# A third Strassen pair in four merge blocks, and one subtraction of 2048 columns for the plain pairs between them

**Profiler page.** How to read it: one execution, slowest core, us unless ns; L and a number is a source line. 1 busy time by engine, 2 the same in 40 slices (tenths; PEclk the granted TensorE clock), 3 DMA queues, 4 the chain that set the end, 5 groups by cost and what they waited for, 6 DMA issues and landing times.

```text
span 1723.3 us, 25512 instructions
## 1 busy us (share of the span) xinstructions
PE 1717.2 (100%) x8652; PEld 1459.6 (85%) x8652; DVE 1306.4 (76%) x1805; ACT 987.8 (57%) x1329; POOL 9.9 (1%) x22
## 2 busy tenths in 40 slices
PE   9999999999999999999999999999999999999999
PEld 7888888888888888888888888888888888888887
DVE  6788876667788888887665667777777777799888
ACT  7765655657854444555654565555555555566454
POOL 0000000000000000000000000000000000000000
PEclk9999999999999999999999999999999999999999
DMA  8566565554456666666755456555555555665565
GB/s 326 185 173 183 171 170 174 173 174 149 159 181 196 198 196 205 207 195 221 291 193 186 147 171 192 182 192 189 186 190 186 189 189 186 203 203 188 199 210 178
DMA packets 90970, 331.06 MB, mean 192 GB/s; under 512 B 10224, under 2 KB 10480, under 8 KB 89872
## 3 DMA queue, kind: packets, MB, share of 16 engines
q1 hardware_dynamic: 89424, 321.96, 56.8%
q0 software_dynamic: 1472, 8.12, 2.6%
HBM read 326.83 MB, written 2.10 MB: 191 GB/s over the span
## 4 chain that ended last, share of the span: by engine, by line
PE 99%; DMA 0%; DVE 0%; SPq 0%; ACT 0%; issue 0%
PE ps L424 22%; PE ps L427 11%; PE ps L643 10%; PE ps L642 10%; PE ps L641 10%; PE ps L405 8%; PE ps L407 8%; PE ps L406 8%; PE ps L527 1%; PE ps L528 1%; PE ps L526 1%; PE ps L571 1%; PE ps L570 1%; PE ps L740 0%; PE ps L585 0%; PE ps L578 0%
## 5 line engine op out<-in xcount | busy, mean ns | idle before, releaser
L1493 DVE TENSOR_TENSOR w_lo<-w_raw,w_hi 128x1024 fp32r<-128x1024 f32 x486 | 589.7, 1223 | 307.4 <-ACT w_hi L914 306.4
L914 ACT ACTIVATE w_hi<-w_raw 128x1024 fp32r<-128x1024 f32 x486 | 507.8, 1056 | 370.4 <-PE ps L427 150.0
L424 PE MATMUL ps<-u,w_hi 128*128 128x512 f32 x1664 | 580.8, 395 | 0.0
L427 PE MATMUL ps<-u,w_lo 128*128 128x256 f32 x1664 | 461.8, 278 | 0.0
L424 PEld LDWEIGHTS ps<-u,w_hi 128*128 128x128 f32 x1664 | 312.1, 188 | 72.1
L427 PEld LDWEIGHTS ps<-u,w_lo 128*128 128x128 f32 x1664 | 312.7, 188 | 0.2
L405 PE MATMUL ps<-w_hi,u 128*128 128x512 f32 x416 | 166.1, 399 | 1.0 <-DVE w_lo L1525 1.0
L407 PE MATMUL ps<-w_hi,u 128*128 128x512 f32 x416 | 162.4, 390 | 0.0
L406 PE MATMUL ps<-w_lo,u 128*128 128x512 f32 x416 | 162.2, 390 | 0.0
L643 PE MATMUL ps<-w_hi,h_lo 128*128 128x512 f32 x256 | 99.6, 389 | 0.0
L405 PEld LDWEIGHTS ps<-w_hi,u 128*128 128x128 f32 x416 | 78.3, 188 | 17.1 <-DVE u L1520 1.4
(11 more groups left out here) (502 smaller groups left out, 2913.7 us busy)
## 6 DMA issues: line engine op xcount, KB each, us to landing
w_raw<-in_stream SPq DMA_DIRECT2D x600, 512.0 KB, 3.4
x_tok<-in_x SPq DMA_DIRECT2D x2, 1024.0 KB, 8.1
mem_raw<-in_mem_by_feature POOLq DMA_DIRECT2D x2, 1024.0 KB, 8.0
x_tok<-in_x POOLq DMA_DIRECT2D x2, 1024.0 KB, 8.9
mem_tok<-in_mem POOLq DMA_DIRECT2D x2, 1024.0 KB, 15.3
x_t<-in_x_t SPq DMA_DIRECT2D x7, 256.0 KB, 5.0
w_raw<-in_stream SPq DMA_DIRECT2D x4, 256.0 KB, 5.0
m_st<-ncm POOLq DMA_DIRECT2D x8, 128.0 KB, 6.4
```

Of the source, the lines that this page charges most:

```text
L424: pe.matmul(ps[:, bank + m, :], w_hi[:, s, lo:lo + P], act[:, kc, :, :].rearrange("p h t -> p (h t)"), start=(kc == 0), stop=False)
L427: mm = pe.matmul(ps[:, bank + m, T:2 * T], w_lo[:, s, lo:lo + P], act[:, kc, 0, :], start=False, stop=(kc == KC - 1))
L914: act.activation(w_hi[:, s, :], w_raw[:, s, :], ACT.Copy).then_inc(hi_made, 1)
L1493: TTo(w_lo[:, s, :], w_raw[:, s, :], w_hi[:, s, :].bitcast(F32), ALU.subtract).then_inc(lo_made, 1)
```

**Starting point.**

| | before |
|---|---|
| median of 3 runs | 1725.6 us |
| the profiled execution, its own time | 1725.04 us |
| its span, first to last instruction | 1723.3 us |
| granted TensorE clock, mean | 1.000 |
| TensorE busy | 1717.2 us (100%) |
| VectorE busy | 1306.4 us (76%) |
| ScalarE busy | 987.8 us (57%) |
| HBM read | 326.83 MB, 191 GB/s over the span |
| chain that ended last | TensorE 99% |

**Task.**

```python
u = rms_norm(x, g_mix)
z = u @ w_in                     # gate_a, gate_b are its last 2 x 2048 columns
y_a = mla_attention(...)
y_b = mlstm(...)
merged = sigmoid(gate_a) * (y_a @ p_a) + sigmoid(gate_b) * (y_b @ p_b)
x = x + merged @ w_out
...                              # cross attention, then the FFN
```

**Change tried.** Blocks 0 to 3 have three fast pairs, at positions 2, 4 and 6, where they had two, at 3 and 6. Blocks 4 to 6 keep two. With that the forms go from six to eight, two for each of blocks 0, 1 and 2 and one for block 3 being made while those blocks run (besides the very first). The low part of a form is now taken at the start of the next step, ahead of that step's other work; before it came behind it. In blocks 0 to 3 the low parts of the plain pairs at 3, 5 and 7 are made by one instruction of 2048 columns, where two of 1024 made them.

```diff
-MFAST = (3, 6)
-MSUMS = MBLOCKS * len(MFAST)
-MFORMS = 3 * len(MFAST)
+MFAST = ((2, 4, 6),) * 4 + ((3, 6),) * 3
+MFIRST = [sum(len(at) for at in MFAST[:b]) for b in range(MBLOCKS + 1)]
+MSUMS = MFIRST[MBLOCKS]
+MFORM = (0, 0, 3, 3, 6, 6, 6)
+MFORMS = 8
-FORM_AT = {(0, 2): 1, (1, 2): 2, (2, 2): 3, (3, 2): 4, (4, 2): 5}
+FORM_AT = {(0, 1): 1, (0, 3): 2, (1, 1): 3, (1, 3): 4, (2, 1): 5, (2, 3): 6, (3, 1): 7}
...
             for n in range(MBLOCKS * KPB):
                 b, p = n // KPB, n % KPB
-                if p == MFAST[-1]:
-                    act.wait_ge(sem("fast_done"), len(MFAST) * (b + 1))
+                if p == MFAST[b][-1]:
+                    act.wait_ge(sem("fast_done"), MFIRST[b + 1])
                     act.activation(um_sum[:, 0, :], ps[:, m_bank(b + 1, 0), :], ACT.Copy).then_inc(sem("extras_read"), 1)
+                if n == 0:
+                    merge_form_high(0)
                 if m_fast(n + 2) is not None:
                     fast_high(G_MERGE + 2 * (n + 2), m_fast(n + 2), um_sum, um_hi)
                 else:
                     split(Pos(G_MERGE), 2 * n)
                     split(Pos(G_MERGE), 2 * n + 1)
-                if n == 0:
-                    merge_form_high(0)
...
+            def pair_low(g):
+
+                s = g % SLOTS
+                raw, high, low = (pair_slots(w, s) for w in (w_raw, w_hi, w_lo))
+                dve.wait_ge(hi_made, g + 2)
+                TTo(low, raw, high.bitcast(F32), ALU.subtract).then_inc(lo_made, 2)
...
             merge_form_sums(0)
+            merge_form_low(0)
             for n in range(MBLOCKS * KPB):
                 b, p = n // KPB, n % KPB
+                if (b, p - 1) in FORM_AT:
+                    merge_form_low(FORM_AT[b, p - 1])
-                if p == MFAST[-1]:
+                if p == MFAST[b][-1]:
                     extra_sums(b, lambda c: m_bank(b + 1, c), um_sum)
                 if p == KPB - 1:
                     merge_main(b)
                 done = m_fast(n + 2)
                 if done is not None:
...
                     fast_sums(g, done, um_sum)
                     fast_lows(g, done, um_sum, um_hi, um_lo)
+                elif b < 4 and p in (1, 3, 5):
+                    pair_low(G_MERGE + 2 * (n + 2))
                 else:
                     split(Pos(G_MERGE), 2 * n)
                     split(Pos(G_MERGE), 2 * n + 1)
-                if n == 0:
-                    merge_form_low(0)
                 if (b, p) in FORM_AT:
                     merge_form_sums(FORM_AT[b, p])
-                if (b, p - 1) in FORM_AT:
-                    merge_form_low(FORM_AT[b, p - 1])
```

More of the change, by code:

```diff
@@ L269, in m_form @@
         def m_form(i):
-            return (nm_hi[:, i, :], nm_sum[:, i, :], nm_lo[:, i, :]) if i < 4 else (
-                nu_hi[:, i - 4, :], nu_sum[:, i - 4, :], nu_lo[:, i - 4, :])
+            return (nm_hi[:, i % 4, :], nm_sum[:, i % 4, :], nm_lo[:, i % 4, :]) if i < 6 else (
+                nu_hi[:, i - 6, :], nu_sum[:, i - 6, :], nu_lo[:, i - 6, :])
         def m_fast(n):
             b, p = n // KPB, n % KPB
-            return len(MFAST) * b + MFAST.index(p) if b < MBLOCKS and p in MFAST else None
+            return MFIRST[b] + MFAST[b].index(p) if b < MBLOCKS and p in MFAST[b] else None
         def pair_slots(w, s):
@@ L693, in merge_fast @@
             def merge_fast(b, p):
-                i = len(MFAST) * (b // 2 if b < 4 else 2) + MFAST.index(p)
+                i = MFORM[b] + MFAST[b].index(p)
                 hi, raw, lo = m_form(i)
@@ L699, in merge_fast @@
                           lambda part: (hi[:, part], lo[:, part]), lambda m: (um_hi[:, m, :], um_lo[:, m, :]),
-                          lambda c: m_bank(b, c), lambda c: m_bank(b + 1, c), p == MFAST[0], p == MFAST[-1])
+                          lambda c: m_bank(b, c), lambda c: m_bank(b + 1, c), p == MFAST[b][0], p == MFAST[b][-1])
             for b in range(MBLOCKS):
@@ L710, in _ @@
                         merged_T(0)
-                    if p == MFAST[0] and b:
+                    if p == MFAST[b][0] and b:
                         pe.wait_ge(sem("mg_parts"), b)
-                    if p == MFAST[0] and b == MBLOCKS - 1:
+                    if p == MFAST[b][0] and b == MBLOCKS - 1:
                         pe.wait_ge(sem("mg_lo"), 2)
-                    if p in MFAST:
+                    if p in MFAST[b]:
                         merge_fast(b, p)
@@ L1925, in merge_form_sums @@
             def merge_form_sums(i):
-                q = MFAST[i % 2]
-                act_t = (y_a, y_b, u)[i // 2]
+                act_t, b = ((y_a, 0), (y_b, 2), (u, 4))[i // 3]
+                q = MFAST[b][i - MFORM[b]]
                 hi, dst, lo = m_form(i)
@@ L1931, in merge_form_sums @@
                 early, late = slice(0, P), slice(P, T)
-                if i == 4:
+                if i in (4, 5):
+                    dve.wait_ge(sem("fast_done"), MFIRST[1] + i - 3)
+                if i == 6:
                     dve.wait_ge(w_used, G_MERGE + 4 * KPB)
@@ L1986, in _ @@
                     g = G_MERGE + 2 * (n + 2)
-                    if p + 2 == MFAST[0] and b:
+                    if p + 2 == MFAST[b][0] and b:
                         dve.wait_ge(sem("mg_parts"), b)
@@ L2324, in lay_out, with double @@
     p_a, p_b, w_out = (np.asarray(i[n])[0] for n in ("p_a", "p_b", "w_out"))
-    def double(w, n0, v, m0):
+    def double(b, w, n0, v, m0):
         both = np.concatenate([w[:, n0:n0 + BLK], v[:, m0:m0 + BLK]], 1)
@@ L2329, in double @@
             pair = both[2 * p * P:(2 * p + 2) * P].reshape(2, P, 1024).copy()
-            if p in MFAST:
+            if p in MFAST[b]:
                 pair[0] = np.roll(pair[0], BLK, axis=1)
             chunks.append(pair)
-    for w in (p_a, p_b):
-        for n in (0, 2):
-            double(w, n * BLK, w, (n + 1) * BLK)
+    for b in range(4):
+        w, n = (p_a, p_b)[b // 2], 2 * (b % 2)
+        double(b, w, n * BLK, w, (n + 1) * BLK)
     for n in range(3):
-        double(w_in, gb0 + n * BLK, w_in, ga0 + (n + 1) * BLK)
+        double(4 + n, w_in, gb0 + n * BLK, w_in, ga0 + (n + 1) * BLK)
     block(w_in, gb0 + 3 * BLK)
```

**Predicted.** TensorE was taken to bound the kernel, VectorE close behind; 9.7 us of stalls less 2.7 us saved made it 7 us slower, 1732.5 us, lowered to 1731.5 us for possible slack. Range 1726.5 to 1736 us in 8 cases of 10.

**After the run.** About level: a run takes 0.39% more time than it did.

| | before | after |
|---|---|---|
| median | 1725.36 us (6 runs, 1725.08 to 1726.65) | 1732.26 us (6 runs, 1731.97 to 1732.57) |
| ratio to before | | 1.0039, 95% interval 1.0027 to 1.0052 |
| span of the profiled execution | 1723.3 us | 1730.4 us |
| blocks 0 to 3 of the merge, by the start of their first matmuls | 488.14 to 657.59, 169.4 us | 488.03 to 664.71, 176.7 us |

The kernel is 6.9 us slower. The span grew by 7.1 us and blocks 0 to 3 by 7.2 us, so all of it lies in the four blocks that the change touches.

A forecast was written before the change was run, and what follows sets the result against it.

The forecast's parts named there:

- a sum that said 1732.5 us: Whole kernel: 9.7 us of stalls in blocks 0 to 3 less 2.7 us saved on TensorE, 7 us slower, 1732.5 us.
- The saving on TensorE: Blocks 0 to 3: one more fast pair each, 12 matmuls fewer, 2.7 us; a block would take 41.6 us.
- The sum of VectorE's work: A block with two forms: pairs, forms and sums cost VectorE 43 us, 44.2 us with waits for TensorE, against TensorE's 41.6.
- the walk through the order: Pairs followed in order: fast pair 6 finds its low parts about 1 us late, plain pair 7 some 0.4 us.
- The estimate of 2.2 us for the plain pair as one instruction: VectorE, plain pairs: 2.3 us each before, estimated at 2.2 us as one instruction of 2048 columns.
- The stalls by block: Blocks 0 to 3: stalls of 3.5, 2.6, 2.9 and 0.7 us, the fourth having one form; 9.7 us in all.
- The allowance: Whole kernel: some loss may hide in slack counted too strictly, so 1731.5 us was said instead of 1732.5 us.
- The way to the other side: VectorE gets far enough ahead in plain pairs, nothing stalls, 12 matmuls come off: 1722.9 us, within 0.2% (that outcome 0.25).

**Why the prediction was right.**

The change made the kernel 6.9 us slower, 1732.26 us against 1725.36 us. The prediction was 1731.5 us, from a sum that said 1732.5 us.

**The main cause** is that VectorE became the longer engine wherever a form is made beside a fast pair, twice in each of the first three blocks and once in the fourth, and that the new place of the forms' low parts made it idle 0.70 us for each of seven forms in the midst of that. Over a fast and a plain pair with a form VectorE takes 12.10 us and TensorE needs 10.24 us, and TensorE waits for the low parts. With the forms' low parts moved behind the weight sums, so that the wait for ScalarE is covered and nothing else differs, the kernel took 1726.91 us: 5.35 us came back. With the forms of the first two blocks left out (all fast pairs used the very first one) these blocks took 41.85 and 41.74 us with no gap, where they took 45.26 and 44.40 us.

**The saving on TensorE**, 12 matmuls at 0.227 us or 2.7 us, was nearly right. The profile counts 12 matmuls fewer. Without forms the first block took 41.85 and the second 41.74 us, where the kernel before has 42.45 and 42.33 us; 0.6 us a block make 2.4 us over four. The rest is not won because in each fast pair six or seven starts lie 0.238 us behind the one before, and not 0.2276 us.

**The sum of VectorE's work**, 43 us a block and 44.2 us with waits, was right for blocks 1 and 2, which took 44.40 and 44.41 us. In block 1 VectorE is busy for 41.67 us and waits 1.40 us for the forms' high parts, 43.1 us in all, and the other idle time is 1.33 us, where 1.3 us was forecast. It was forecast as waits for TensorE; the largest piece of it, 0.57 us, was one for ScalarE's high part of a weight pair. Block 0 took 45.26 us, the longest of the four, as the walk through the order had it. The estimate of 2.2 us for the plain pair as one instruction came out at 2.21 us, start to start. The trace agrees: the subtractions of the low parts took 692, 1218 and 2286 ns. But a part of the fixed cost was hidden before already: two instructions of 1024 columns take 2.28 us start to start, so joining them gains 0.07 us and not the 0.15 us of the durations.

**The stalls by block** were forecast as 3.5, 2.6, 2.9 and 0.7 us, 9.7 us in all. Against blocks without gaps (41.85 us for the first, 41.74 us for the others) they were 3.4, 2.7, 2.7 and 0.9 us, 9.6 us in all. The gaps ahead of and within the last fast pair of block 0 cost 0.9 and 0.3 us (about 1 us was forecast), that ahead of the plain pair behind it 0.2 us and a slow start (0.4 us was forecast). The forecast named no others, but TensorE also stops within the fast pair at 4 and ahead of the plain pair at 5, 0.3 and 0.2 us with a slow start each, and in block 0 for 0.7 us ahead of the fast pair at 4. The sum holds all the same, since the length of these blocks follows VectorE's.

**The allowance** of 1 us for slack counted too strictly was not needed. The sum as it stood, 1732.5 us, was nearer to the 1732.26 us measured.

**The single instruction** of 2048 columns was forecast to cost 0.4 us or so ahead of one plain pair in a block. Undone alone, it gave back 0.90 us; undone when the forms' low parts had been moved too, about 0.5 us (1726.91 to 1726.46 us; the intervals of the two overlap, but the four blocks are 0.4 us shorter in the profile as well). It costs most where VectorE has slack: with two fast pairs a block it took the kernel from 1725.19 to 1726.95 us, 1.76 us, all of it at the one plain pair in a block that follows a form. There it starts only when ScalarE has made both halves' high parts, and ScalarE was held up for 4.21 us until the form's sums came. The prediction didn't see that cost, and the expectation for that run, 1725.4 us, missed it.

**The way to the other side**, that nothing stalls and the kernel takes 1722.9 us, asks for less work on VectorE and not only for a better order: with the forms' low parts moved and the plain pairs in two instructions again it took 1726.46 us, still 3.6 us above that. What is left is the second form of a block. The third pair's own sums and low parts fit, for the blocks without forms lost nothing. One form fits as well once VectorE no longer waits for it: with the low parts moved the fourth block took 41.84 us, 0.1 us above a block without forms, and the blocks with two forms 42.8 to 43.7 us. That spreading the forms over more blocks would win the rest was not tested.

**What to carry to other kernels.**

Before work is taken off the engine that bounds a stage by giving more to a helper, add up the helper's whole cycle, start to start and with its waits, and set it against the bounding engine's shorter cycle: 0.6 us less for a block on one side was bought with 6.0 us more work on the other (35.65 to 41.67 us). That engine had 6.7 us idle, so the busy times alone would have let it pass; but the change brought 1.4 us of new waits, and 1.3 us of other idle time stayed. An operation that needs another engine's answer to the operation just before it should have independent work between the two; here that place alone was worth 5.35 us. Joining two instructions whose halves are awaited separately, or made ready separately, saves one start (0.07 us here) and gives up the overlap of both (1.76 us over four places, with two fast pairs a block).

**What the runs showed of the hardware.**

A wait costs more than the idle time that the profile shows for it. On VectorE the wait for a form's high part shows as 0.70 us, but the instruction behind the last of the form's sums starts 0.99 us after it (517.06 to 518.05), and with the low part moved 0.21 us after it (504.68 to 504.89). That is 0.78 us for each, because without a wait an instruction starts before the record of the one ahead has ended. Seven times 0.78 us is 5.5 us, which accounts for the 5.35 us that moving the forms' low parts gave back, where seven times 0.70 us would be 4.9 us.

On TensorE the matmul's record in the even stream is 0.39 us and the next start 0.23 us on; behind each of the 18 gaps the first matmul took 0.50 us and the next started 0.34 us on, about 0.11 us more. That makes 2.0 of the 9.6 us of stalls. No run shows that they made the kernel longer by as much: a TensorE that starts more quickly would have come sooner to its next wait for VectorE.
